# Eight tile transposes of a hybrid decoder step, moved from the first expert pass into the merge

## What was changed

The eight tiles of phase "E" are given to "G", which now has 63; "E" is empty. The output projection keeps its eight, so the 24 rounds of gates and branches turn 55 tiles in 48 places instead of 47, and seven of the places turn two. The first pass no longer turns tiles; it loads the same 128 raw tiles as before.

```diff
-TILES = {"M": (0, 16, 1), "P": (16, 9, 2), "R": (25, 7, 1), "N": (32, 7, 2), "G": (39, 55, 2), "Q": (94, 26, 2),
-         "E": (120, 8, 2)}
+TILES = {"M": (0, 16, 1), "P": (16, 9, 2), "R": (25, 7, 1), "N": (32, 7, 2), "G": (39, 63, 2), "Q": (102, 26, 2),
+         "E": (128, 0, 2)}
...
             def merge_tile(j):
 
                 n, places = TILES["G"][1] - DT, 6 * DT
-                if (j + 1) * n // places > j * n // places:
+                for _ in range(min(j + 1, places) * n // places - min(j, places) * n // places):
                     turn_tile("G")
```

## What the kernel has to compute

```python
gates = jax.nn.sigmoid(gate_pre.reshape(B, T, N_BRANCH, D_MODEL))
x = x + jnp.sum(gates * bproj, axis=2) @ w_out        # the merge of three branches
x = x + peer(rmsnorm(x, norm_ffn), pk_wq, pk_k1, pk_k2, pk_u, pk_v)

def block(xb):                                        # in peer: 128 tokens
    ...
    v1, i1 = lax.top_k(s1, PK_TOPK)
    v2, i2 = lax.top_k(s2, PK_TOPK)
    ...
    eidx = jnp.take_along_axis(cidx, pos, axis=-1)
    gate = jax.nn.softmax(top, axis=-1)
    act = jax.nn.gelu(jnp.einsum('thkd,td->thk', u_tab[eidx], xb), approximate=False)
    return jnp.einsum('thk,thkd->td', gate * act, v_tab[eidx])
```

## Baseline

| what | value |
|---|---|
| measured time, median of 3 (range) | 2346.05 us (2345.08 to 2349.17) |
| profiled execution, its own time | 2342.2 us |
| its span in the profile | 2340.1 us |
| TensorE busy | 2189.3 us (94%) |
| VectorE busy | 1737.0 us (74%) |
| ScalarE busy | 926.2 us (40%) |
| GpSimd busy | 882.0 us (38%) |
| moved by DMA | 611.54 MB, mean 261 GB/s |

### Its profile

The page is one execution under the profiler, slowest core; times in us unless marked ns, Lnnn a source line. Parts: engine busy times, 40 slices in busy tenths (PEclk is TensorE's granted clock), DMA queues, the critical chain, the costliest instruction groups (busy, mean ns, idle before and its releaser), DMA issues.

```text
span 2340.1 us, 39798 instructions
## 1 busy us (share of the span) xinstructions
PE 2189.3 (94%) x15510; PEld 2014.7 (86%) x15510; DVE 1737.0 (74%) x3102; ACT 926.2 (40%) x1585; POOL 882.0 (38%) x1063
## 2 busy tenths in 40 slices
PE   6998987998889999899999999999997999999997
PEld 4666777985589998788988899999997999999996
DVE  4657686545745555578799898888876798899988
ACT  3333342211232222221344677777762333333332
POOL 4311310112105555255321054444443366566651
PEclk9998998999979999899999999999999999999999
DMA  5543741115619999578676499999999999999994
GB/s 169 163 136 90 259 115 34 62 48 160 243 49 295 304 304 301 176 246 276 213 240 201 144 345 372 374 355 355 375 359 370 372 388 395 400 400 395 405 402 163
DMA packets 306618, 611.54 MB, mean 261 GB/s; under 512 B 29344, under 2 KB 194224, under 8 KB 305408
## 3 DMA queue, kind: packets, MB, share of 16 engines
q0 software_dynamic: 89968, 315.00, 37.6%
q1 hardware_dynamic: 198032, 268.83, 33.7%
q10 hardware_dynamic: 18432, 25.17, 2.9%
HBM read 484.45 MB, written 124.45 MB: 260 GB/s over the span
## 4 chain that ended last, share of the span: by engine, by line
PE 53%; DVE 25%; DMA 13%; issue 4%; ACT 3%; POOL 2%; SPq 0%; DVEq 0%; ACTq 0%; POOLq 0%
PE PS L1284 53%; DMA RAW<-in_vT 6%; DMA u_rows<-arena 5%; DVE ACC L2841 4%; DVE LO L2641 4%; DVE arena L1986 4%; POOL u_rows L645 2%; DVE WL L2675 1%; DVE arena L2026 1%; DVE AIN L2670 1%; ACT HI L1147 1%; DMA gate_table<-GST 1%; DVE arena L1995 1%; DVE arena L2253 1%; DVE arena L1992 1%
## 5 line engine op out<-in xcount | busy, mean ns | idle before, releaser
L1147 ACT ACTIVATE HI<-RAW 128x1024 fp32r<-128x1024 f32 x256 | 271.3, 1060 | 401.2 <-PE PS L1284 206.1
L2641 DVE TENSOR_TENSOR LO<-RAW,HI 128x1024 fp32r<-128x1024 f32 x256 | 312.8, 1223 | 134.2 <-ACT HI L1147 133.3
L789 POOL DMA_INDIRECT GU<-u_rows,EIDX x160 | 226.6, 1416 | 408.2 <-DVE ACTG L2821 312.5
L1284 PE MATMUL PS<-HT,W 128*128 128x272 f32 (+1 forms) x1504 | 357.9, 398 | 16.6 <-DVE HT L2033 10.9
L1284 PE MATMUL PS<-XH,HI 128*128 128x384 f32 x1024 | 351.6, 343 | 15.8 <-DVE LO L2641 8.4
L1284 PEld LDWEIGHTS PS<-HT,W 128*128 128x128 f32 (+1 forms) x1504 | 283.2, 190 | 85.6 <-issue 25.3
L1284 PE MATMUL PS<-WH,HI 128*128 128x384 f32 x1024 | 343.6, 336 | 14.1 <-DVE WL L2675 12.1
L797 POOL DMA_INDIRECT GROW<-in_vT,EIDX x160 | 277.6, 1735 | 203.5 <-DVE ACC L2841 149.3
L1284 PE MATMUL PS<-XL,HI 128*128 128x384 f32 x1024 | 343.8, 336 | 0.0
L1284 PE MATMUL PS<-XH,LO 128*128 128x384 f32 x1024 | 343.6, 336 | 0.0
L1284 PE MATMUL PS<-WH,LO 128*128 128x384 f32 x1024 | 342.7, 335 | 0.0
(11 more groups left out here) (289 smaller groups left out, 3693.7 us busy)
## 6 DMA issues: line engine op xcount, KB each, us to landing
RAW<-in_uT SPq DMA_DIRECT2D x128, 512.0 KB, 6.5
RAW<-in_vT SPq DMA_DIRECT2D x128, 512.0 KB, 8.2
arena<-in_uT POOLq DMA_DIRECT2D x78, 512.0 KB, 5.4
W<-in_w_in SPq DMA_DIRECT2D x58, 512.0 KB, 5.5
u_rows<-arena POOLq DMA_DIRECT2D x216, 128.0 KB, 4.1
table_a<-AX ACTq DMA_DIRECT2D x128, 192.0 KB, 5.5
gate_table<-GST SPq DMA_DIRECT2D x48, 512.0 KB, 10.8
AIN<-table_a SPq DMA_DIRECT2D x128, 192.0 KB, 9.5
```

Of the source, the lines that this page charges most:

```text
L789: pool.indirect_dma_start(out=GU[n % NGU][0:P], out_offset=None, in_=flat_u, in_offset=bass.IndirectOffsetOnAxis(ap=at, axis=0)).then_inc( ...
L1147: nc.scalar.activation(HI[:, s % NRING], RAW[:, s % NRING], ACT.Copy).then_inc(S("hi"), 1)
L1284: return nc.tensor.matmul(out, lhsT, rhs, start=first, stop=last)
L2641: dve.tensor_tensor(LO_[:, s % NRING], RAW[:, s % NRING], HI[:, s % NRING].bitcast(F32), ALU.subtract).then_inc(S("lo"), 1)
```

## Timing with the edit

The edit cost 0.95% of the run time.

The changed kernel takes 2366.83 us (median; 2365.93 to 2371.69) against 2345.57 us of the kernel before on the same chip: ratio 1.0095, 95% interval 1.0073 to 1.0116. The change makes the kernel 21 us slower.

What follows compares the result with a forecast made beforehand. The prediction took TensorE and the DMA engines as close limits in the merge, and VectorE as pace-setter in the first pass from 1164 us on. It summed 2346 + 30 - 13 = 2363 us, range 2347 to 2379.

Steps and rivals of the forecast that it cites:

- The merge was forecast 30 us longer: In the merge, eight more loads and eight more stores were taken to cost 30 us, all on the path.
- two prices: For the eight tiles added to the merge: about 27 us by bytes, 38 us by the pace of turning tiles.
- The pace of the turning: In the merge, 45 tiles turned in 215 us, 4.8 us each, put the eight added tiles at 38 us.
- The price by bytes: In the merge, eight tiles of 1.05 MB each at 305 GB/s were put at about 27 us.
- Hardly any room for another transfer: In the merge, TensorE and the DMA engines, at 0.98 and 0.97 of their time, were taken as nearly full.
- the weight splits wait behind VectorE's waits: In the merge, VectorE waits for the store from two tiles earlier, delaying splits that feed TensorE; no size of its own.
- The first pass was forecast to give back 13 us: In the first expert pass, removing eight transposes and two store waits was taken to win 13 us, 16 at most.
- "most of" VectorE's 10 us: In the first expert pass, eight transposes of 1.25 us leave VectorE, 10 us, most of it really won from 1164 us on.
- its 6 us of waits: In the first expert pass, VectorE's two waits of 4.13 and 1.89 us for stores of turned tiles would go.
- The way to the other side: Merge slack absorbs the tiles for under 10 us, the pass wins its full 16: about 2339 us; faster had chance 0.10.

## Looking back

### Why the prediction was right

**The main cause.** The merge has two buffers for turned tiles. VectorE may turn a tile only when the store of the tile two before has landed; while it waits, the weight splits that stand behind the transpose in its order wait too, and TensorE with them. One such round trip took 9.13 us for two tiles: in the trace of the changed kernel one buffer is used at 725.80 and again at 734.93 us. At 4.57 us a tile 55 tiles need 251 us (an estimate from this one round trip), where TensorE's products need 215. In the trace the 55 tiles were turned from 695.70 to 954.06 us, 4.78 us each, and VectorE waited for a store before 45 of the merge's 63 tiles (30 of 55 in the kernel before). There 47 tiles were turned from 695.08 to 919.08 us, 4.87 us each, beside a TensorE that was busy for 214.76 of 220 us: the two were in balance (of the chain that ended last, from 690 to 970 us, the stores of one buffer had 39% and TensorE's products 22%), and the eight tiles tipped it. With three input and three output buffers for two thirds of the tiles, and the same transfers and transposes, the kernel took 2340.72 instead of 2366.83 us, and the rounds 207.3 instead of 240.0 us.

**The merge was forecast 30 us longer; it was 29.1 us in the rounds and up to 6.5 in the projection.** The size was near, in part by luck. The forecast took 30 us between two prices. The pace of the turning (45 tiles in 215 us, 4.8 us each, 38 us for eight) named the real limit: from the first to the last tile of the rounds the turning took 34.4 us longer. The price by bytes, 27 us, stood for a limit that the runs exclude, and it pulled the number down to what the rounds then measured.

**"Hardly any room for another transfer" was wrong.** The forecast read a DMA share of 0.97 to 0.98 at 301 to 312 GB/s as a full DMA system. But eight loads and eight stores added to the kernel before, without turning, left the rounds only 3.2 us longer at 323 GB/s (the kernel 5.8 us, interval 0 to 8.7), and three buffers moved all 55 tiles at 330 GB/s. In the changed kernel itself the share went down, to 0.92, with more tiles to move: the DMA engines waited too.

**How the wait reaches TensorE was said, but only in part.** The forecast had the weight splits wait behind VectorE's waits. That is what happened: TensorE's waits for the split went from 5.2 to 23.9 us in the rounds. Not foreseen was the clock. After 5.66 us without work TensorE came back at a granted clock of 0.50, and over the rounds the clock was 0.95 instead of 1.00; TensorE's busy time for nearly the same matmuls (1595 and 1605 in the rows) rose from 214.76 to 226.12 us. The waits (+18.7) and the slower matmuls (+11.4) make up the 30 us by which the stretch of the rounds grew. So the waits that the forecast described cost some 19 us in the rounds, and the rest of what it reckoned came from a clock that it had not reckoned with. With three buffers both are gone together.

**Eight transposes are cheap; their waits are not.** Eight more transposes of a resident tile in the merge changed nothing that can be measured: 2348.13 against 2346.1 us, ratio 1.0004 (0.9984 to 1.0024). In the changed kernel all of TensorE's waits for a split follow one of the seven rounds that turn three tiles; with the extra transposes alone eight rounds had three as well, and TensorE waited only 3.4 us in the rounds.

**The first pass was forecast to give back 13 us; it gave 8.3.** This is the term that was mis-sized, by 5 us. Taking the tiles out of the pass alone shortened it by 8.8 us in the trace and the kernel by 5 (the interval reaches 9.6). The forecast took "most of" VectorE's 10 us and part of its 6 us of waits, and did not ask how long TensorE stood still there: 5.04 us in the stretch from 1164 to 1200 us. Once VectorE was relieved, TensorE was busy for 36.00 of 36.00 us in the stretch where it had been busy for 30.96: it took over as the limit before all of VectorE's gain was used. That this is what bounds the gain is read from the traces; no run tested it.

**The sum.** Forecast 30 - 13 = 17 us slower, 2363 us; measured 21 us slower, 2366.83. The smaller gain of the pass, some 5 us, is about as large as that difference. The way to the other side, tiles absorbed by slack in the merge, exists only with more buffers: with three the same tiles cost the rounds nothing, and what is left is the pass's gain.

**What stays open.** Whether two buffers would do if the tiles were spread evenly over the rounds, or turned behind the split and not ahead of it, was not tried; the estimate of 251 us for 55 tiles speaks against the first. Whether the third input or the third output buffer did it was not separated; the waits recorded were all for stores. The kernel with three buffers goes back to two for its last 21 tiles, and there TensorE still waited 7.4 us for a split before the projection, as in the changed kernel (7.4 us; 1.7 to 4.6 us in kernels with the 47 tiles of before); that stretch with three buffers was not tried.

### What to carry to other kernels

A transfer chain with two buffers has a pace of its own, the time of one round trip divided by two. Compute that pace from one buffer's uses in the timeline before adding work, and compare it with the engine that it runs beside; here 9.13 us for two tiles, 4.57 us each, makes 215 us for 47 tiles, and TensorE was busy for 215 of 220 us, with nothing left. A third buffer took 26 us off the changed kernel, and it was found in space that is written only later in the same stage.

A high busy share of the DMA engines did not show that no more bytes go through: 0.97 to 0.98 stood beside 301 to 312 GB/s, and 330 GB/s went through with three buffers. Look at GB/s beside the share, and at who waits for what: where the next transfer is issued only after an earlier one has landed, as here, the number in flight can be the limit.

### What the hardware showed that was not expected

- The DMA share and the rate are not tied: 0.98 at 312 GB/s, 0.92 at 293 and 0.98 at 330 GB/s, in the same stage of three kernels. The Trainium skill, "DMA: Bandwidth & Descriptors", Anatomy of one DMA, gives each transfer a fixed part of about 2.0 us, mostly the wait until the last byte is confirmed in memory, and a part by bytes at 436 GB/s. By it a 128 KB store would take 2.3 us, an estimate; the stores of one buffer took 4.4 us to land in the middle case, with others beside them, so the runs agree that landing is far longer than the bytes alone but do not show the 2.0 us.
- A wait of TensorE costs more than its own length. The one of 5.66 us was followed by matmuls at half clock: from 738 to 740 us 11 began, where 19 do at full clock.
